# Weight matrices stored in DRAM chunk by chunk, 8 KB in one piece for each partition

**Trace summary.** The page is one execution under the profiler, slowest core; times in us unless marked ns, Lnnn a source line. Parts: engine busy times, 40 slices in busy tenths (PEclk is TensorE's granted clock), DMA queues, the critical chain, the costliest instruction groups (busy, mean ns, idle before and its releaser), DMA issues.

```text
span 1255.6 us, 18012 instructions
## 1 busy us (share of the span) xinstructions
PE 1185.2 (94%) x7398; PEld 776.4 (62%) x7398; DVE 385.5 (31%) x696; ACT 237.3 (19%) x449; POOL 100.3 (8%) x127
## 2 busy tenths in 40 slices
PE   6999999999889999999998399999999999999996
PEld 5888888778666766888887154444444444444442
DVE  1203572385323334232111752222211222222222
ACT  2112124123422222321001311111111111111112
POOL 0001120000332322000000400000000000000000
PEclk9999999999999999999999689999999999999999
DMA  8774566675688889335356738999999999999981
GB/s 282 241 256 143 171 210 225 195 244 136 215 273 310 293 279 307 127 126 185 103 167 241 292 135 313 394 394 394 394 394 395 394 394 394 394 394 394 394 310 37
DMA packets 187948, 343.36 MB, mean 273 GB/s; under 512 B 7640, under 2 KB 91864, under 8 KB 187896
## 3 DMA queue, kind: packets, MB, share of 16 engines
q1 hardware_dynamic: 172288, 287.95, 64.2%
q0 software_dynamic: 14464, 52.68, 12.2%
q10 hardware_dynamic: 1152, 2.10, 0.4%
HBM read 320.47 MB, written 22.20 MB: 273 GB/s over the span
## 4 chain that ended last, share of the span: by engine, by line
PE 89%; DVE 6%; ACT 2%; DMA 1%; issue 1%; POOL 0%; DVEq 0%; ACTq 0%
PE psum L988 35%; PE psum L686 18%; PE psum L710 9%; PE psum L648 6%; PE psum L1038 4%; PE psum L723 4%; PE psum L1193 2%; PE psum L997 2%; ACT arena L1240 2%; DVE arena L1808 2%; PE psum L1007 1%; PE psum L1181 1%; DVE arena L1553 1%; DMA arena<-arena 1%; PE psum L1132 1%
## 5 line engine op out<-in xcount | busy, mean ns | idle before, releaser
L988 PE MATMUL psum<-arena 128*128 128x264 f32 x2048 | 473.4, 388 | 0.0
L988 PEld LDWEIGHTS psum<-arena 128*128 128x128 f32 x2048 | 386.1, 190 | 82.2 <-issue 18.6
L1240 ACT ACTIVATE arena<-psum 128x256 f32<-128x256 f32 (+3 forms) x276 | 117.9, 442 | 632.4 <-PE psum L988 263.2
L686 PE MATMUL psum<-arena 128*64 128x512 f32 x1024 | 228.9, 598 | 0.9 <-ACT arena L1240 0.9
L686 PEld LDWEIGHTS psum<-arena 128*64 128x64 f32 x1024 | 73.4, 138 | 141.7 <-issue 141.6
L710 PE MATMUL psum<-arena 128*64 128x512 f32 x512 | 113.4, 595 | 11.1 <-ACT arena L1240 11.1
L1801 DVE SCALAR_TENSOR_TENSOR arena<-arena,psum 128x256 f32<-128x256 f32 x32 | 13.5, 422 | 346.4 <-ACT arena L1240 346.4
L648 PEld LDWEIGHTS psum<-arena 128*128 128x128 bf16 x2304 | 70.7, 99 | 28.0 <-issue 28.0
L1654 DVE SCALAR_TENSOR_TENSOR arena<-arena 128x512 f32<-128x512 f32 x64 | 54.8, 916 | 105.5 <-ACT arena L1240 90.4
L1240 ACT ACTIVATE arena<-arena 128x1024 f32<-128x1024 f32 (+7 forms) x67 | 58.7, 903 | 150.6 <-DVE arena L1694 84.8
L710 PEld LDWEIGHTS psum<-arena 128*64 128x64 f32 x512 | 35.3, 137 | 78.9 <-issue 64.0
(11 more groups left out here) (233 smaller groups left out, 641.5 us busy)
## 6 DMA issues: line engine op xcount, KB each, us to landing
arena<-in_w_gate SPq DMA_DIRECT2D x64, 1024.0 KB, 13.5
arena<-in_w_up SPq DMA_DIRECT2D x64, 1024.0 KB, 14.1
arena<-in_w_down SPq DMA_DIRECT2D x64, 1024.0 KB, 12.8
arena<-in_w_in SPq DMA_DIRECT2D x48, 1024.0 KB, 5.3
arena<-in_state_ret POOLq DMA_DIRECT2D x16, 1024.0 KB, 6.8
out_ret_s<-arena POOLq DMA_DIRECT2D x16, 1024.0 KB, 7.6
arena<-in_w_mem_kv SPq DMA_DIRECT2D x8, 1024.0 KB, 9.5
arena<-in_cache_mem_k POOLq DMA_DIRECT2D x8, 1024.0 KB, 5.9
```

The costliest lines, as they stand in the source:

```text
L686: mm = pe.matmul(psum[64 * a:64 * a + SLOTS, 2, :], XgT[:, half, k, :], w[:, :, 256 * a:256 * a + 256], start=k == 0, stop=k == KT - 1)
L988: mm = pe.matmul(ps(task)[:, 0:T], w[:, k, (i % 2) * P:(i % 2 + 1) * P], rhs[:, k, :], start=k == 0, stop=k == KT - 1 and not two)
L1240: steps.did(nc.scalar.activation(out, in_, func, **kw), sem)
```

**Old kernel.**

| what | value |
|---|---|
| measured time, median of 3 runs | 1258.98 us (1251.85 to 1262.05) |
| span of the profiled execution | 1255.6 us; its own time is not recorded apart |
| TensorE busy | 1185.2 us, 94% of the span |
| VectorE, ScalarE, GpSimd busy | 31%, 19%, 8% |
| moved by all transfers | 343.36 MB, mean 273 GB/s |
| packets | 187948, of which 91864 under 2 KB and 187896 under 8 KB |
| chain that ended last, by engine | TensorE 89%, VectorE 6%, ScalarE 2%, DMA 1% |
| issue to landing of a 1 MB chunk, median | w_gate 13.5 us, w_up 14.1, w_down 12.8, w_in 5.3, w_mem_kv 9.5 |
| chain at the start | load of memT 4.06 us, then ScalarE, TensorE, VectorE; first weight product at 15.64 us |

**Reference program.**

```python
xn = rmsnorm(x, norm_mix);  z = xn @ w_in                 # [1024, 12288]
u_x, u_y, q, k, v, g, mq, gates = split(z)
h = rg_lru(causal_conv(u_x), w_r, w_i, ...)               # recurrent branch
a_out = (h * gelu(u_y)) @ w_branch_lru
o = retention(rotary(q), rotary(k), v, state)             # retention branch
b_out = (silu(g) * norm(o)) @ w_branch_ret                # [2048, 1024]
c_out = softmax_attention(mq, mem_k, mem_v) @ w_branch_mem   # mem_k, mem_v: norm(mem) @ w_mem_kv
x = x + (sig(g_a) * a_out + sig(g_b) * b_out + sig(g_c) * c_out) @ w_out
t = rmsnorm(x, norm_ffn)                                  # 32 experts, two for each token
for e in range(32):
    x += weight[:, e] * ((silu(t @ w_gate[e]) * (t @ w_up[e])) @ w_down[e])
```

**Patch.** The host stores each weight array in the order in which the kernel loads it: chunk by chunk, and in each chunk the 2048 numbers of a partition side by side. A chunk of w_in was 1024 rows of 1 KB that lay 48 KB apart; a chunk of w_gate or w_up was four rows of 2 KB, and one of w_down two rows of 4 KB, for each partition. Each is now one row of 8 KB for each partition. The two gate matrices w_r and w_i are stored as one row of 4 KB for each partition. What lands in the slots, the order of the loads and every wait are the same.

```diff
--- before.py
+++ after.py
@@ -353,8 +353,8 @@
         uses[bank] += 1
 
 
-    def wide(w, col, row=0):
-        return w[row:row + D, col:col + 256].rearrange("(k p) n -> p k n", p=P)
+    def wide(w, c, row=0):
+        return w[row, c]
 
     chunks, chunk_of, last_task = [], {}, []
 
@@ -371,18 +371,18 @@
             continue
         c = task[1] // 2
         if kind in ("mk", "mv"):
-            chunk(kind, c, wide(dram["w_mem_kv"], (0 if kind == "mk" else D) + c * 256))
+            chunk(kind, c, wide(dram["w_mem_kv"], (0 if kind == "mk" else D // 256) + c))
         elif kind == "lru_out":
-            chunk(kind, c, wide(dram["w_branch_lru"], c * 256))
+            chunk(kind, c, wide(dram["w_branch_lru"], c))
         elif kind == "mem_out":
-            chunk(kind, c, wide(dram["w_branch_mem"], c * 256))
+            chunk(kind, c, wide(dram["w_branch_mem"], c))
         elif kind == "x2":
-            chunk(kind, c, wide(dram["w_out"], c * 256))
+            chunk(kind, c, wide(dram["w_out"], c))
         elif kind == "ret_out":
-            chunk(kind, c, wide(dram["w_branch_ret"], c * 256))
-            chunk("ret_out2", c, wide(dram["w_branch_ret"], c * 256, D))
+            chunk(kind, c, wide(dram["w_branch_ret"], c))
+            chunk("ret_out2", c, wide(dram["w_branch_ret"], c, 1))
         else:
-            chunk(kind, c, wide(dram["w_in"], OFF[kind] + c * 256))
+            chunk(kind, c, wide(dram["w_in"], OFF[kind] // 256 + c))
     NCH = len(chunks)
     ring_uses = [len(range(s, NCH, RING1)) if s < RING1 else 0 for s in range(RING)]
 
@@ -745,12 +745,12 @@
                 sp.dma_start(memT[:, 4 * h:4 * h + 4], dram["memT"].rearrange("(k p) n -> p k n", p=P)[:, 4 * h:4 * h + 4]).then_inc(mem_in[h], 16)
             sp.dma_start(const, dram["const"][:, NROPE + NMASK:]).then_inc(const_in, 16)
             sp.dma_start(chan, dram["chan"]).then_inc(const_in, 16)
-            sp.dma_start(slot[:, 0, :].rearrange("p (k n) -> p k n", k=KT), chunks[0]).then_inc(chunk_loaded[0], 16)
+            sp.dma_start(slot[:, 0, :], chunks[0]).then_inc(chunk_loaded[0], 16)
             sp.dma_start(xT[:], dram["xT"].rearrange("(k p) n -> p k n", p=P)).then_inc(x_in, 16)
             for n in range(1, NCH):
                 if n == 8:
-                    sp.dma_start(wr, dram["w_r"].rearrange("n c d -> c n d")).then_inc(gate_in, 16)
-                    sp.dma_start(wi, dram["w_i"].rearrange("n c d -> c n d")).then_inc(gate_in, 16)
+                    sp.dma_start(buf("wr"), dram["w_r"]).then_inc(gate_in, 16)
+                    sp.dma_start(buf("wi"), dram["w_i"]).then_inc(gate_in, 16)
                     sp.dma_start(sconv, dram["sconv"].rearrange("p (k j b) -> p k j b", k=KT, j=3)).then_inc(gate_in, 16)
                     sp.dma_start(slru, dram["slru"].rearrange("p (k b) -> p k b", k=KT)).then_inc(gate_in, 16)
                     sp.dma_start(rout, dram["router"].rearrange("(k p) n -> p k n", p=P)).then_inc(gate_in, 16)
@@ -765,24 +765,16 @@
                 if n >= RING1:
 
                     full(sp, last_task[n - RING1])
-                sp.dma_start(slot[:, n % RING1, :].rearrange("p (k n) -> p k n", k=KT), chunks[n]).then_inc(
+                sp.dma_start(slot[:, n % RING1, :], chunks[n]).then_inc(
                     chunk_loaded[n % RING1], 16)
 
-            wg = dram["w_gate"].rearrange("g e (k p) f -> (g e) p k f", p=P)
-            wu = dram["w_up"].rearrange("g e (k p) f -> (g e) p k f", p=P)
-            wd = dram["w_down"].rearrange("g e (k p) d -> (g e) p k d", p=P)
-
             def expert_part(e, i):
 
-                w = (wg, wu, wg, wu, wd, wd)[i]
-                if i < 4:
-                    lo = 4 * (i // 2)
-                    return w[bass.ds(e, 1), :, lo:lo + 4, :].rearrange("a p k f -> p (a k) f")
-                lo = 2 * (i - 4)
-                return w[bass.ds(e, 1), :, lo:lo + 2, :].rearrange("a p k f -> p (a k) f")
+                w = dram[("w_gate", "w_up", "w_gate", "w_up", "w_down", "w_down")[i]]
+                return w[bass.ds(e, 1), i // 2 if i < 4 else i - 4].rearrange("a p n -> p (a n)")
 
             def into(s, i):
-                return slot[:, s, :].rearrange("p (k n) -> p k n", k=4 if i < 4 else 2)
+                return slot[:, s, :]
 
 
             sp.wait_ge(ret_ready, VT)
@@ -795,8 +787,7 @@
                 sp.dma_start(into(i, i), expert_part(1, i)).then_inc(chunk_loaded[i], 16)
 
             for i in range(4):
-                sp.dma_start(last_gate_up[:, i, :].rearrange("p (k n) -> p k n", k=4),
-                             expert_part(EXPERTS - 1, i)).then_inc(last_gate_up_loaded, 16)
+                sp.dma_start(last_gate_up[:, i, :], expert_part(EXPERTS - 1, i)).then_inc(last_gate_up_loaded, 16)
 
             part_used = (tiles03_used, tiles03_used, gate_up_full, gate_up_full, down01_used, y_full)
 
@@ -1902,9 +1893,15 @@
         "state_conv": x["state_conv"][0], "state_ret": x["state_ret"][0],
         "cache_mem_k": x["cache_mem_k"][0], "cache_mem_v": x["cache_mem_v"][0],
     }
-    for n in ("w_in", "w_mem_kv", "w_r", "w_i", "w_branch_lru", "w_branch_ret", "w_branch_mem", "w_out", "w_gate",
-              "w_up", "w_down"):
-        arrays[n] = x[n][0]
+    for n in ("w_in", "w_mem_kv", "w_branch_lru", "w_branch_ret", "w_branch_mem", "w_out"):
+        w = x[n][0]
+        arrays[n] = f(w.reshape(w.shape[0] // D, KT, P, w.shape[1] // 256, 256).transpose(0, 3, 2, 1, 4)).reshape(
+            w.shape[0] // D, w.shape[1] // 256, P, CHUNK)
+    for n in ("w_r", "w_i"):
+        arrays[n] = f(x[n][0].transpose(1, 0, 2)).reshape(P, KT * P)
+    for n, k in (("w_gate", 4), ("w_up", 4), ("w_down", 2)):
+        w = x[n][0]
+        arrays[n] = f(w.reshape(EXPERTS, 2, k, P, w.shape[-1]).transpose(0, 1, 3, 2, 4)).reshape(EXPERTS, 2, P, CHUNK)
     nc = bacc.Bacc("TRN2", target_bir_lowering=False, num_devices=1)
     dram = {n: nc.dram_tensor(f"in_{n}", a.shape, F32, kind="ExternalInput").ap() for n, a in arrays.items()}
     outs = {n: nc.dram_tensor(f"out_{n}", s, F32, kind="ExternalOutput").ap() for n, s in _OUTS.items()}
```

**Predicted.** The prediction took TensorE, not the weight transfers, to bound projections and experts. Projections 0, experts 0, and start and small copies -1 to -3 us gave about 1257 us, with a range of 1248 to 1266.

**After the run.** Slower: a run takes 0.54% more time than it did.

The kernel became a little slower: 1267.58 us as a median of 20 runs (1258.30 to 1276.17) against 1259.53 us of the kernel before (1251.85 to 1274.91, 20 runs). The ratio, which is taken over executions in the fast of the chip's two states and so is not quite that of the medians, is 1.0054, with a 95% interval of 1.0033 to 1.0076. The profiled execution has a span of 1267.3 us, against 1255.6 before; single executions scatter by more than the change, so a profile tells where time can go and the interval tells how much goes there.

What follows compares the result with a forecast made beforehand.

Steps and rivals of the forecast that it cites:

- its sum: Whole kernel: projections 0, experts 0, start and small copies that share the queues -1 to -3 us, so about 1257 us.
- The bound: Projections and experts: TensorE, busy 286.33 of 290 us and 194.16 of 200 us, sets the pace, not the weight transfers.
- The strongest way to a slower kernel: Expert stage: longer packets moving 4% slower make TensorE wait 1.3 us in some 16 pairs, ending about 1279 us; slower: 0.09.
- the start and small copies that share the queues: Kernel start and small copies on the queues that carry the weights: a gain, -1 to -3 us.
- the projections at 0: Projections, which read 1 KB rows before the change: no change, 0 us, as TensorE is busy 286.33 of 290 us.

**Why the prediction was wrong.**

**The main cause.** The forecast was 1257 us, in a range of 1248 to 1266; the kernel took 1267.58, against 1259.53 before. The change made the kernel slower because the weight chunks that are loaded beside GpSimd's loop over the 16 retention states (store a state, copy a row, wait for it, broadcast it, load a state) now travel in packets of 8 KB instead of 1 KB, and the 4 KB row that GpSimd waits for in each round lands later. With only the 20 chunks of that stage in the new layout and all other weights as before, the kernel took 1269.70 us against 1259.46 (ratio 1.0088, 1.0055 to 1.0120). With the row copied one state earlier, so that GpSimd hardly waits for it (10.4 us in all instead of 119.6), the new layout took 1256.00 us and the old one 1255.55: the loss was gone. That the change stayed within 1%, which the forecast gave a chance of 0.85, is luck: its sum had no term that makes the kernel slower.

**The bound was read rightly where it was read.** The prediction said that TensorE and not the transfers of weights sets the pace in the projections and in the experts, and that weights landing sooner earn nothing. For the experts that held: in their first half a batch of 32 gate and up products takes 7.02 us before and after, while SyncE's wait for free buffers grew from 141.5 to 352.1 us. The only gain there was 1.0 us in the profiled executions, from the second half: such a batch took 7.13 to 7.19 us before and 7.02 after, and the period of a pair of experts was 31.93 us before (1061.07 to 1093.00) and is 31.76 us after. Why it was longer before is open.

**The strongest way to a slower kernel was the wrong one.** The prediction feared that longer packets move more slowly in the experts. They did not: from 1000 to 1200 us the rate was 394 GB/s before and 397 after, and the transfers' share of the engines fell from 1.04 to 0.98.

**The step that failed** is the sum's treatment of what shares the transfer engines with the weights. It put the start and small copies that share the queues at -1 to -3 us, without a working for the sign, and the projections at 0, because TensorE was busy for 286.33 of 290 us there and so could gain nothing; that it could lose was not asked. The sign was wrong: the row is such a small copy, and in the branches, a part of the projections, 10.53 us were lost in the profiled executions. While a chunk and the states were under way together, GpSimd's queue and that of the weights got about equal numbers of packets, 128 to 113 before and 53 to 51 after, in stretches of 1.5 us. With packets of 8 KB instead of 1 KB for the weights, GpSimd's queue fell from 0.50 to 0.22 MB there. The total of bytes does not change, but the order in which they land does: in one round 0.59 MB of weights moved before the row landed, after the change a whole chunk of 1.05 MB. GpSimd's waits for the row grew from 106.6 to 119.6 us, the longest from 8.8 to 11.5 us.

**How a late row reaches the end.** The loop issues the next state load only after the row has landed and been broadcast. A late row makes a late load, then a late state update on VectorE, and VectorE then has work that TensorE waits for: 8.0 us in one wait in the profile after. The stage of the branches took 244.62 us before and 255.15 us after in the profiled executions. The profile before did show this chain close to the edge, though the prediction did not use it: VectorE already kept TensorE waiting there, 3.7 us once and 3.2 us once.

**Size of packet, not place.** With the same 20 chunks in one contiguous block each, but read in rows of 1 KB, the kernel took 1260.76 us (ratio 0.9994, 0.9961 to 1.0028). The profiled execution of that kernel still had a wait of TensorE of 8.5 us. So such a wait is not tied to packets of 8 KB; that they only make it more frequent fits the times, but the waits were not counted over many executions.

**What stays open.** How much of the row's lateness comes from the weight bytes that move ahead of it, and how much from its last small packets, each of which may stand behind an 8 KB packet. With the states also in rows of 8 KB the time came back (ratio 0.9983, 0.9949 to 1.0017) and the two queues shared the bytes evenly where both had work (0.31 and 0.34 MB), but the longest wait for a row was still 10.8 us. GpSimd issued the transfers faster as well, so what brought the time back in that run is not shown.

**What to carry to other kernels.**

Before making one stream's packets longer, look at who else uses the transfer engines in that stretch, and above all for an engine that waits for a small copy it has just issued. A stream that is off the critical path can slow one that is on it, with no byte more. Such a copy is better issued one round ahead: with that edit both layouts ended 0.4 to 0.6% below the kernel before.

**What the runs showed of the hardware.**

- At the start, from 14 to 20 us, with only weights and inputs loading, the old layout moved 348 to 349 GB/s in three profiled executions and the new one 419 to 429 in five. Row length and place in DRAM changed together there. In the branches they can be told apart: a chunk that moved alone ran at 386 to 389 GB/s in rows of 1 KB even out of one contiguous block (371 to 372 and 440.5 to 441.5 us of the kernel with such blocks), and at 434 to 451 in rows of 8 KB (441 to 442 and 485.5 to 486.5 us of the kernel after). So rows of 1 KB cost rate. With 2 and 4 KB rows in the experts the rate was 394, with 8 KB 397, at TensorE's pace.
- In three stretches of 1.5 us in which two queues that share the transfer engines both had work, they moved about as many packets each, whatever the packets held: 53 packets with 0.22 MB beside 51 with 0.42 MB, 128 with 0.50 beside 113 with 0.12, and 38 with 0.31 beside 41 with 0.34. The Trainium skill, "DMA: Bandwidth & Descriptors", section "Issuing engines are not separate DMA queues", says that transfers of all issuing engines run on the same 16 engines and interleave, as these rows show.
- The 2.52 us that the profiled execution after lost at the start are not shown to be the layout's. TensorE stood idle there for 3.07 us in both kernels, but after that idle time it had a granted clock of 0.55 to 0.60 until 20 us, near the lower level of 1.2 GHz, and before full clock. The first 64 weight products took 15.46 us instead of 14.05. With the old layout at the start and the new one only in the branches, they took 17.01 us at a clock of 0.50. With the new layout at the start, they took 14.05 us at full clock in both runs with the old rows or blocks in the branches, but 17.04 us at 0.50 with the row copied earlier and 15.55 us at 0.54 to 0.61 with the states in rows of 8 KB. So the low clock came with either layout, in one of three executions with the old one and in three of five with the new one.
